# Output products of two attentions from rounded parts in place of fp32

## The edit

The output products of both attentions become three products of rounded parts for each tile. ScalarE makes the high parts of their first two chunks in twelve pieces between the heads, and that of the third chunk behind the heads, in the place of the values (`v_parts`). VectorE makes the low part of the first chunk in six pieces between the heads, those of the others behind them. The outputs of the heads are kept as a high part, in the place of `oT`, and a low part (`o_lo`). TensorE waits for the low part in place of `oT`. Some semaphores are shared, to make room for one.

```diff
@@ -745,16 +759,16 @@ (TensorE: the output product)
-                    self.name, self.heads, self.tiles = name, heads, Tiles(name)
+                    self.name, self.heads, self.tiles = name, heads, Tiles(name, split=True)
...
-                    pe.wait_ge(o_ready, self.heads + max(ms[-1] // 2 + 1, ks[-1] // 2 + 1))
+                    pe.wait_ge(o_low, self.heads + max(ms[-1] // 2 + 1, ks[-1] // 2 + 1))
...
                         for k in ks:
-                            mm(bank[:, j * T:(j + 1) * T], self.tiles.next(), oT[:, k, :], k == 0 and j == 0, k == KD - 1,
-                               lin_ready if j and k == KD - 1 else None)
+                            three(bank[:, j * T:(j + 1) * T], self.tiles.next(), (o_hi[:, k, :], o_lo[:, k, :]),
+                                  k == 0 and j == 0, k == KD - 1, lin_ready if j and k == KD - 1 else None)
                             self.tiles.used()
@@ -1571,8 +1585,21 @@ (ScalarE: the high parts)
-            def attention(first):
+            def attention(first, product):
+                def high_piece(n, piece):
+                    lo, hi = CT // 6 * piece, CT // 6 * (piece + 1)
+                    if piece == 0:
+                        act_e.wait_ge(slot_in[n % RING], 16 * (n // RING + 1))
+                        act_e.wait_ge(ring_free, n - 1)
+                    ins = nc.scalar.activation(high_of(n)[:, lo * P:hi * P], ring[:, n % RING, lo * P:hi * P], ACT.Copy)
+                    if piece == 5:
+                        ins.then_inc(high_in, 1)
                 for i in range(H + 5):
+                    if 3 <= i < 15:
+                        high_piece(PLAN[product] + (i - 3) // 6, (i - 3) % 6)
...
-                        nc.scalar.activation(oT[:, 2 * four:2 * four + 2, :].rearrange("p a t -> p (a t)"),
+                        nc.scalar.activation(o_hi[:, 2 * four:2 * four + 2, :].rearrange("p a t -> p (a t)"),
                                              B[4 + four][:, :], ACT.Copy).then_inc(o_ready, 1)
+                high_part(PLAN[product] + 2, wait=False)
@@ -1723,8 +1751,9 @@ (and the same for fox_o and ffn2_1)
-            attention(0)
+            attention(0, "mla_o")
             first_high_part("ffn2_0")
+            act_e.wait_ge(ring_free, PLAN["mla_o"] + 1)
             high_part(PLAN["ffn2_0"] + 1, wait=False)
@@ -2107,10 +2137,32 @@ (VectorE: the low parts)
-            def attention(first, entry):
+            def attention(first, entry, product):
+                def low_piece(piece):
+                    n = PLAN[product]
+                    if piece == 0:
+                        dve.wait_ge(high_in, SPLIT_AT[product])
+                    ins = low_tiles(n, CT // 6 * piece, CT // 6 * (piece + 1))
+                    if piece == 5:
+                        ins.then_inc(low_in, 1)
+                def output_low(four):
+                    dve.wait_ge(o_ready, first // 4 + four + 1)
+                    pair = slice(2 * four, 2 * four + 2)
+                    V.tensor_tensor(o_lo[:, pair, :].rearrange("p a t -> p (a t)"), B[4 + four][:, :],
+                                    o_hi[:, pair, :].rearrange("p a t -> p (a t)").bitcast(F32),
+                                    ALU.subtract).then_inc(o_low, 1)
                 for i in range(H + 4):
                     if i == 2:
                         entry()
+                    if 9 <= i < 15:
+                        low_piece(i - 9)
+                    if i >= 10 and i % 4 == 2:
+                        output_low((i - 10) // 4)
...
+                output_low(3)
                 if not first:
                     dve.sem_inc(qk_used, 1)
+                for c in (1, 2):
+                    low_part(product, c)
```

More of the change, by code:

```diff
@@ L124 @@
 WHOLE = [n for n in NORM if n not in ("ffn1_0", "ffn2_0", "ffn1_1", "mix_1", "ffn2_1", "mix2")]
+OUTS = ["mla_o", "fox_o"]
 SPLIT_AT, FIRST, _at = {}, {}, 0
[L127 to L130, removed]
+for _name, _n in [("ffn1_0", FFC + 1), ("mla_o", chunks_of(64)), ("ffn2_0", FFC + 1), ("ffn1_1", FFC + 1),
+                  ("fox_qkv", chunks_of(192)), ("fox_o", chunks_of(64)), ("ffn2_1", FFC + 1)]:
+    if _name in OUTS:
+        SPLIT_AT[_name] = _at + 1
+        _at += _n
+    else:
+        SPLIT_AT[_name], FIRST[_name] = _at, len(FIRST)
+        _at += _n - 1
 SPLIT_AT["mix_in"] = _at + 1
@@ L147, in held_tiles @@
             return 2 * KD, 3 * KD
+    for name in OUTS:
+        if n == PLAN[name] + 2:
+            return 0, 2 * KD
     return 0, CT
@@ L209, in two_block_kernel @@
         high_first = rounded_view("high_first", [P, CT * P])
+        attn_parts = rounded_view("attn_parts", [P, 18 * P + 4 * T + H * P])
         attn = sb("attn", [P, 18 * P + 4 * T + H * P])
@@ L237, in two_block_kernel @@
         qT, kT = qk[:, 0:H, :], qk[:, H:2 * H, :]
+        v_parts = rounded_view("v_parts", [P, 2 * D])
         v_tok = sb("v_tok", [P, 2, D])
+        o_hi = rounded_view("o_hi", [P, KD, T])
         oT = sb("oT", [P, KD, T])
+        o_lo = attn_parts[:, 26 * P:42 * P].rearrange("p (a t) -> p a t", t=T)
         sqh = sb("sqh", [P, 2, 2, T])
@@ L315, in high_of @@
             aside = [PLAN[name] for name in FIRST] + [PLAN[name] + FFC for name in APART]
+            if n in [PLAN[name] + 2 for name in OUTS]:
+                return v_parts
             return high_first if n in aside else high[:, n % HIGH, :]
@@ L369, in two_block_kernel @@
         turned, pt_ready, pv_done = sem("turned"), sem("pt_ready"), sem("pv_done")
-        o_scaled, o_turned, o_ready = sem("o_scaled"), sem("o_turned"), sem("o_ready")
+        o_scaled, o_turned, o_ready, o_low = sem("o_scaled"), sem("o_turned"), sem("o_ready"), sem("o_low")
         qk_used, qk_padded, dec_rows = sem("qk_used"), sem("qk_padded"), sem("dec_rows")
-        f_ready, f_abs, f_ln, logf_ready, dec_sum, dec_ready = (
-            sem("f_ready"), sem("f_abs"), sem("f_ln"), sem("logf_ready"), sem("dec_sum"), sem("dec_ready"))
+        f_ready, logit_abs, logit_ln, logf_ready, dec_sum, dec_ready = (
+            sem("f_ready"), sem("logit_abs"), sem("logit_ln"), sem("logf_ready"), sem("dec_sum"), sem("dec_ready"))
         ple_t, ple_e = sem("ple_t"), sem("ple_e")
         silu_in, silu_e = sem("silu_in"), sem("silu_e")
-        ba_ready, ba_abs, ba_ln, bg_ready = sem("ba_ready"), sem("ba_abs"), sem("ba_ln"), sem("bg_ready")
+        ba_ready, bg_ready = sem("ba_ready"), sem("bg_ready")
         rows_ready, gdiff, gdecay, dn_qk, dn_ready = (
@@ L1778, in _ @@
             high_part(fox + 3)
-            act_e.wait_ge(f_abs, 1)
+            act_e.wait_ge(logit_abs, 1)
             st.link(nc.scalar.activation(small[:, 96:128], small[:, 64:96], ACT.Exp, scale=-1.0))
             nc.scalar.preload_act_table_set("natural_log")
-            nc.scalar.activation(small[:, 128:160], small[:, 96:128], ACT.Ln, bias=ones[:, 0:1]).then_inc(f_ln, 1)
+            nc.scalar.activation(small[:, 128:160], small[:, 96:128], ACT.Ln, bias=ones[:, 0:1]).then_inc(logit_ln, 1)
             nc.scalar.preload_act_table_set("natural_log_exp_and_others")
@@ L1804, in _ @@
             fox_out(3)
-            attention(H)
+            attention(H, "fox_o")
             first_high_part("ffn2_1")
+            act_e.wait_ge(ring_free, PLAN["fox_o"] + 1)
             high_part(PLAN["ffn2_1"] + 1, wait=False)
@@ L1828, in flat_pair @@
                 return t[:, lo:lo + 2, :].rearrange("p a t -> p (a t)")
-            act_e.wait_ge(ba_abs, 1)
+            act_e.wait_ge(logit_abs, 2)
             st.done(nc.scalar.activation(small[:, 64:72], small[:, 32:40], ACT.Exp, scale=-1.0))
@@ L1833, in _ @@
             st.link(nc.scalar.activation(small[:, 72:80], small[:, 48:56], ACT.Exp, scale=-1.0))
-            nc.scalar.activation(small[:, 80:88], small[:, 72:80], ACT.Ln, bias=ones[:, 0:1]).then_inc(ba_ln, 1)
+            nc.scalar.activation(small[:, 80:88], small[:, 72:80], ACT.Ln, bias=ones[:, 0:1]).then_inc(logit_ln, 1)
             nc.scalar.preload_act_table_set("silu_and_others")
@@ L2342, in _ @@
             mla_values(0)
-            attention(0, lambda: mla_values(1))
+            attention(0, lambda: mla_values(1), "mla_o")
             out_product("mla_o", "ffn2_0")
@@ L2393, in _ @@
             V.scalar_tensor_tensor(out=small[:, 64:96], in0=zf, scalar=-1.0, in1=zf, op0=ALU.mult,
-                                   op1=ALU.max).then_inc(f_abs, 1)
+                                   op1=ALU.max).then_inc(logit_abs, 1)
             low_part("fox_qkv", 3)
-            dve.wait_ge(f_ln, 1)
+            dve.wait_ge(logit_ln, 1)
             V.scalar_tensor_tensor(out=small[:, 0:32], in0=zf, scalar=0.0, in1=small[:, 128:160], op0=ALU.min,
@@ L2420, in _ @@
             fox_values(0)
-            attention(H, lambda: fox_values(1))
+            attention(H, lambda: fox_values(1), "fox_o")
             out_product("fox_o", "ffn2_1")
@@ L2480, in ba_logits @@
```

(4 more changed lines are left out.)

## What the kernel has to compute

```python
D_MODEL, SEQ = 1024, 256                 # 16 heads of 64 in both attentions
def mla_mixer(...):                      # first layer
    ...
    o = block_causal_attention(q, k, v)
    return o.reshape(b, s, MLA_HEADS * MLA_V) @ w_o
def fox_mixer(...):                      # second layer
    ...
    o = block_causal_attention(q, k, v, decay)
    return o.reshape(b, s, hd) @ w_o
def first_block(h, ...):
    for i in range(2):
        h = h + 0.5 * swiglu(rms_norm(h, g_ffn1[i]), ...)
        h = h + mixer(rms_norm(h, g_mix[i]))        # mla, then fox
        h = h + 0.5 * swiglu(rms_norm(h, g_ffn2[i]), ...)
        h = h + gate * (p[i] @ ple_w_proj[i])
```

## Where the time went without the edit

| | |
|---|---|
| time, median of 3 (lowest to highest) | 1748.88 us (1747.41 to 1750.51) |
| time of the profiled execution | 1746.63 us |
| its span | 1744.7 us |
| TensorE busy | 1637.0 us (94%) |
| VectorE busy | 992.4 us (57%) |
| ScalarE busy | 603.8 us (35%) |
| chain that ended last | TensorE 75%, DMA 19%, VectorE 3%, ScalarE 2% |
| TensorE's matmuls on `oT` and the ring (640 records) | 142.7 us |

### Profiler output for the unedited kernel

One profiled execution on the slowest core, in us unless ns is written; L12 is line 12 of the kernel. 1 busy time (PEld: TensorE's weight loads), 2 busy tenths in 40 slices (PEclk: granted clock), 3 DMA queues, 4 the chain that ended last, 5 costly groups with the idle time before them and its releaser, 6 DMA issues.

```text
span 1744.7 us, 26105 instructions
## 1 busy us (share of the span) xinstructions
PE 1637.0 (94%) x10504; PEld 1314.8 (75%) x10504; DVE 992.4 (57%) x1648; ACT 603.8 (35%) x777; POOL 28.0 (2%) x50
## 2 busy tenths in 40 slices
PE   7999999999999999999999999999989788777877
PEld 6999858899998999888989998999854343334333
DVE  7788655588766778865487785788331111111112
ACT  5333344433435433465444334553421000000001
POOL 3000001100000000000000000000000000000000
PEclk9999999999999999999999999999989999999999
DMA  7545442444554555444155555332599999999996
GB/s 280 187 180 183 181 179 74 181 181 180 188 223 167 186 197 193 181 166 163 59 195 187 196 194 197 130 142 76 243 376 421 421 422 423 422 422 422 421 423 267
DMA packets 49239, 415.65 MB, mean 238 GB/s; under 512 B 5616, under 2 KB 5648, under 8 KB 7824
## 3 DMA queue, kind: packets, MB, share of 16 engines
q1 hardware_dynamic: 49104, 414.61, 60.7%
q10 hardware_dynamic: 64, 0.03, 0.0%
HBM read 413.54 MB, written 1.05 MB: 238 GB/s over the span
## 4 chain that ended last, share of the span: by engine, by line
PE 75%; DMA 19%; DVE 3%; ACT 2%; issue 1%; SPq 0%; DVEq 0%; ACTq 0%
PE bank L536 67%; DMA sb_moe_ring<-experts 18%; PE bank L1235 6%; DMA sb_ring<-weights 1%; DVE sb_ring_lo L1991 1%; ACT sb_high L1509 1%; PE bank L722 1%; PE bank L819 0%; DMA sb_h<-xT 0%; SPq L470 0%; DVE sb_x_parts L2020 0%; PE bank L740 0%; DVE sb_gate_r L2052 0%; DVE sb_lnv L2027 0%; ACT sb_x_parts L1520 0%
## 5 line engine op out<-in xcount | busy, mean ns | idle before, releaser
L1991 DVE TENSOR_TENSOR sb_ring_lo<-sb_ring,sb_high 128x2304 fp32r<-128x2304 f32 (+4 forms) x184 | 352.6, 1917 | 130.1 <-ACT sb_high L1509 129.4
L536 PE MATMUL bank<-sb_x_parts,sb_high 128*128 128x512 f32 (+1 forms) x1792 | 405.8, 365 | 3.0 <-DVE sb_ring_lo L1991 3.0
L536 PEld LDWEIGHTS bank<-sb_x_parts,sb_high 128*128 128x128 f32 x1792 | 317.2, 189 | 51.8 <-DVE sb_ring_lo L1991 4.2
L1509 ACT ACTIVATE sb_high<-sb_ring 128x3072 fp32r<-128x3072 f32 x100 | 275.6, 2756 | 143.8 <-PE bank L536 115.7
L536 PE MATMUL bank<-sb_x_parts,sb_ring_lo 128*128 128x256 f32 x1632 | 257.9, 284 | 0.0
L536 PEld LDWEIGHTS bank<-sb_x_parts,sb_ring_lo 128*128 128x128 f32 x1632 | 228.4, 192 | 6.7
L536 PE MATMUL bank<-sb_act_hi,sb_ring_lo 128*128 128x256 f32 x704 | 197.7, 281 | 0.0
L536 PE MATMUL bank<-sb_act_hi,sb_high 128*128 128x256 f32 x680 | 191.2, 281 | 1.0 <-DVE sb_ring_lo L1991 0.5
L536 PE MATMUL bank<-sb_act_lo,sb_high 128*128 128x256 f32 x680 | 190.1, 280 | 0.0
L1235 PE MATMUL bank<-sb_moe_ring,sb_act 128*32 128x512 f32 x512 | 129.7, 653 | 42.3 <-DMA sb_moe_ring<-experts 42.3
L1551 ACT ACTIVATE sb_expg<-sb_gate_r 128x256 f32<-128x256 f32 x88 | 36.9, 420 | 340.5 <-DVE sb_gate_r L2054 340.4
(11 more groups left out here) (388 smaller groups left out, 1912.0 us busy)
## 6 DMA issues: line engine op xcount, KB each, us to landing
sb_ring<-weights SPq DMA_DIRECT2D x133, 1536.0 KB, 6.6
sb_moe_ring<-experts SPq DMA_DIRECT2D x185, 1024.0 KB, 21.5
sb_qk<-experts SPq DMA_DIRECT2D x4, 1024.0 KB, 15.0
sb_moe_ring<-experts SPq DMA_DIRECT2D x8, 256.0 KB, 18.1
sb_h<-xT SPq DMA_DIRECT2D x2, 512.0 KB, 6.7
sb_ring<-weights SPq DMA_DIRECT2D x2, 512.0 KB, 7.5
sb_oT<-experts SPq DMA_DIRECT2D x1, 1024.0 KB, 15.8
sb_pin<-pT SPq DMA_DIRECT2D x1, 512.0 KB, 18.0
```

The costliest lines, as they stand in the source:

```text
L536: ins = nc.tensor.matmul(o, l, r, start=start, stop=stop, skip_group_check=True)
L1509: nc.scalar.activation(high_of(n)[:, lo * P:hi * P], ring[:, n % RING, lo * P:hi * P], ACT.Copy).then_inc(done, 1)
L1991: return V.tensor_tensor(ring_lo[:, n % RING, cols], ring[:, n % RING, cols], high_of(n)[:, cols].bitcast(F32), ALU.subtract)
```

## Timing with the edit

Change in run time: -0.35%.

| | before | after |
|---|---|---|
| time, median (lowest to highest), 6 runs each | 1748.51 us (1747.41 to 1750.51) | 1741.68 us (1740.82 to 1743.24) |
| profiled execution, its span | 1746.63, 1744.7 us | 1743.24, 1741.5 us |

The ratio is 0.9965, with a 95% interval of 0.9954 to 0.9975: 6.1 us less, between 4.4 and 8.0. The two medians lie 6.8 us apart. The profile caught the slowest of the six executions after.

The account below looks back on a forecast made before the run. TensorE was taken to set the time throughout the output product. 13.4 us gained, less 2.4 for splits in the attentions and 2 at the FFN entries, is 9 us: 1740.0 us, range 1736.0 to 1745.0.

Parts of the forecast that it names:

- the gain of the products: Output products of both attentions: 6.7 us less each on TensorE, from 27.8 to 21.1 us; 13.4 us in the two.
- the loss at the entries: Start of the FFN behind each attention: the shorter product moves a load wait in front of TensorE, 1 us each.
- the cost of the splits: Inside the attentions: split pieces on VectorE and ScalarE do not fit the gaps at some heads, 1.2 us for each attention.
- the price of three rounded products: Output product: three matmuls of 256 columns at about 0.110 us, 0.33 us a tile against 0.435 for fp32.
- the way to the other side: Heads of both attentions: pieces break their pace, 0.6 us at each of 12 heads, 14.4 us; time about 1752 us.
- The splits of the second and third chunk: Behind the heads: they fall where VectorE waited 13.38 us for TensorE, and cost nothing.
- the forecast's own wait: FFN entry: ScalarE waits for a chunk's load, rounds it, then makes the last input pair; TensorE waits 1 us each.
- all of the gain reaches the end: After the dense chunks: the expert stage begins its loads when they are done, so all 9 us reach the end.

## Looking back

### Why the prediction was right, and where its terms were off

The measured outcome is 6.1 us less (ratio 0.9965 [0.9954, 0.9975]; medians 1741.68 after 1748.51 us). Its main cause is TensorE's price of the output products: in the trace each of the two fell from 27.94 to 23.25 us, 9.4 us together. With all the splits kept and one fp32 product for each tile put back, the kernel took as long as the kernel before (1746.95 against 1747.29 us). Of the 9.4 us the profiled execution gives back 5.3 at once at the entries of the FFNs behind: 4.1 us are TensorE's two waits for inputs, 2.1 and 2.0, and 1.2 us a lower clock behind the first. The prediction was 1740.0 us in a range of 1736.0 to 1745.0: way and range were right. It made the gain 9 us from three terms, and each of them was off in size. They partly made up for each other: it put the gain of the products 4.0 us too high and the loss at the entries 3.3 us too low in this profile (2.0 where the clock stays up), but the cost of the splits 2.4 us too high. That the median came within 2 us of the forecast is in part luck.

**The gain of the products, forecast 13.4 us, was 9.4.** The step that failed is the price of three rounded products, 0.33 us a tile by the forecast. It was drawn from 141 matmuls in a window of 20 us, in the FFN behind the first attention of the kernel before, as if they had the mix of whole chunks: 40 short ones, of 256 columns, to 16 long ones, of 512. A chunk there is 8.37 us, so the window held 2.4 chunks, and it held the stretch of 24 short matmuls three times and the two other stretches, 16 long and 16 short, hardly more than twice. By the timeline some 107 of the 141 are short and 34 long, where whole chunks would have 101 and 40. The timeline has the price plainly:

```profile
340.15 0.28 PE L536 MATMUL bank<-sb_act_hi,sb_high 128*128 128x256 f32 x1
...
342.98 3.79 PE L536 MATMUL bank<-sb_x_parts,sb_high 128*128 128x512 f32 x16
...
346.61 2.08 PE L536 MATMUL bank<-sb_x_parts,sb_ring_lo 128*128 128x256 f32 x16
```

From 340.15 to 342.98 us lie the 24 short products of one chunk: 0.118 us each, 0.354 a tile. The 16 long ones take 3.63 us, 0.227 each, and not the 0.22 that twice 0.110 would be. After the change the output product runs at 0.355 us a tile; 64 tiles are 22.7 us, with the transposition between them 23.25.

**The splits between the heads, forecast to cost 1.2 us for each attention, cost nothing.** Heads took 32.73 and 32.38 us after 32.76 and 32.40. The forecast saw rightly that the pieces (0.63 and 0.68 us) fill the gaps and overfill them at some heads; it took what sticks out for TensorE's loss. That the pipeline over several heads has slack for this is the likely reason, argued and not tested by itself. With all the splits in place and fp32 products on the low weights alone, the kernel took 1746.95 us, ratio 0.9997 [0.9988, 1.0007] to the kernel before. This also answers the way to the other side, broken pace of the heads for 14 us: none of it was seen. The splits of the second and third chunk, forecast to be free in the 13.38 us that VectorE waited behind the heads, were free: VectorE still waited 1.75 us there for TensorE.

**The entry of the FFN, forecast to give back 1 us each, gave back 3.35 and 1.93.** That a shorter product brings a wait in front of TensorE was right. The forecast named the wrong chain: the last input pair behind ScalarE's high part of the third chunk. With that high part alone moved behind the pair, TensorE's waits stayed at 2.0 us. The chain is one step ahead of it. ScalarE stands 8.5 us waiting for the load of the FFN's second chunk, then rounds it (2.77 us), loads a table (1.28 us) and only then makes the first inputs; VectorE's low part of that chunk (3.36 us) begins when these are through, and stands ahead of the inputs k = 4. That load begins when 24 of the 64 tiles are multiplied: it was issued at 309.73 in place of 311.23 us, 1.5 us earlier, where TensorE reached the FFN 4.1 us earlier. With the low part cut to 4 tiles the wait for k = 4 went, and 0.9 us for the last pair came to light, the forecast's own wait. With two pairs of inputs rounded ahead of the second chunk, and the third chunk's high part behind the last pair, no wait was left: entries of 6.41 and 6.42 us, and 1735.83 us, ratio 0.9936 [0.9919, 0.9952]. That shows the cause: it is the order of ScalarE's work, and the time spent waiting for the load was free for the inputs.

The Trainium skill, "ScalarE: Activation LUTs", section "What ACT_TABLE_LOAD costs", puts the load itself at about 1283 ns; the trace agrees, with 1.28 us in that chain.

**TensorE's clock** made the first entry longer than the second, 3.35 against 1.93 us over before. Behind the wait of 2.11 us the granted clock was 0.50 in the stretch of 330 to 332 us, 1.2 of 2.4 GHz, and pairs of matmuls took 0.64 in place of 0.35 us. No term of the forecast held that. It isn't a fixed price of the change: three more waits of 2.0 us, one in the same profile and two in the run with the third chunk moved, left the clock at 1.00. Why it fell behind this one stays open. The Trainium skill, "TensorE: Matmul & The Clock Gate", section "What's actually happening", gives these two states of the clock, 1.2 and 2.4 GHz. The trace agrees: the granted clock is 1.00 from 328.0 to 328.4 us, 0.50 from 328.8 to 332.1 and 1.00 again from 332.2, so that 0.70 and 0.95 are the means of windows of 2 us that have both.

**What adds up.** From the first score of an attention to the second chunk of the FFN behind it, the run with the third chunk's high part moved, in which the clock didn't fall, takes 2.57 and 2.84 us less than the kernel before, and the stretch between the two stages another 0.6: 6.0 together, where the ratio says 6.1. In the profiled executions before and after the spans differ by 3.2 only: the two stages lose 1.37 and 2.78 and the stretch between them 0.58, while the stretches ahead of and behind them were 0.64 and 0.89 us longer. Those outer stretches also differ by as much between runs whose code there is the same: the first score came between 264.80 and 267.48 us. The stretch behind took 862.96 to 864.32 us in the six profiles, 863.02 before and 862.96 in the fastest kernel, without order by the time of the kernel: that all of the gain reaches the end, as forecast, holds within that scatter. The 0.6 us between the two attentions are in the four kernels with the rounded products (478.9 us, before 479.50) and not in the one with fp32 products (479.74). They lie at the entry of the second layer's first FFN, where TensorE waited 0.48 us for the last pair of inputs before the change (0.49 with the fp32 products put back) and doesn't after. The row is that of the first product of this pair, before and then after:

```profile
554.53 0.50 PE L536 MATMUL bank<-sb_x_parts,sb_high_first 128*128 128x512 f32 x1 [0.48 <-DVE sb_x_parts L2020]
```

```profile
553.23 0.50 PE L550 MATMUL bank<-sb_x_parts,sb_high_first 128*128 128x512 f32 x1
```

Why the pair comes in time after wasn't tested.

### What to carry to other kernels

When a stage on the bounding engine gets shorter, ask for each engine that feeds the next stage from which event its chain starts: a chain that starts early in the shortened stage keeps most of its length, and what it lacks comes back as a wait. An in-order engine that stands waiting for a load while other inputs of the next stage could be made is the first place to look. For the price of an instruction, take the distance of starts inside one unmixed run of it, and not a count over a window that holds no whole number of periods.

### What the runs showed that was not expected

A wait of 2.11 us was followed, as one of four waits of 2.0 to 2.1 us, by a granted clock of 0.50; that cost about 1.2 us (an entry of 10.36 against 9.13 to 9.22). And 12 pieces of 0.68 us on VectorE and 24 of 0.63 us on ScalarE, put into gaps of 0.74 and 0.91 us a head that they nearly filled, moved TensorE's heads by less than 0.05 us.
